# The last normalisation of a decoder block: token tile 0 scaled by one engine, after the squares of tile 1, and stored in one transfer

### What does this kernel compute?

```python
def rms_norm(x, g):
    y = x * lax.rsqrt(jnp.mean(x * x, axis=-1, keepdims=True) + NORM_EPS)
    return y * g

# ... attention branches, merged and added to x ...
h2 = rms_norm(x, norm2_g[layer])
x = x + jnp.square(jax.nn.relu(h2 @ w_up[layer])) @ w_down[layer]   # (256, 1024)
return rms_norm(x, normf_g)
```

### What was edited?

ScalarE no longer scales tile 0's first half between the squares of tile 0 and those of tile 1; it scales the whole of tile 0, 1024 channels, after the last square of tile 1, and then its half of tile 1. VectorE multiplies the whole of tile 0 by normf_g after both residual sums of tile 0 are made, where before it did so for the first half only, and it no longer scales tile 0's second half. Tile 0 is stored by one transfer of 512 KB; tile 1 is stored in two halves as before.

```diff
--- before.py
+++ after.py
@@ -334,12 +334,13 @@
                 load(DOWN_B[0], DOWN_B[1] + c)
             load(*LAST_A)
             load(*LAST_B)
-            for t in range(2):
-                for n, made in enumerate((y_first, y_second)):
-                    sp.wait_ge(made, t + 1)
-                    sp.dma_start(out_v[:, t, 512 * n:512 * n + 512], nat_b[:, t, 512 * n:512 * n + 512]
-                                 ).then_inc(y_stored, 16)
-            sp.wait_ge(y_stored, 64)
+            sp.wait_ge(y_first, 1)
+            sp.dma_start(out_v[:, 0, :], nat_b[:, 0, :]).then_inc(y_stored, 16)
+            for n, made in enumerate((y_first, y_second)):
+                sp.wait_ge(made, 2 - n)
+                sp.dma_start(out_v[:, 1, 512 * n:512 * n + 512], nat_b[:, 1, 512 * n:512 * n + 512]
+                             ).then_inc(y_stored, 16)
+            sp.wait_ge(y_stored, 48)
 
         @block.gpsimd
         def _(pool):
@@ -595,19 +596,18 @@
 
                 act.wait_ge(x3_rstd, t + 1)
                 act.wait_ge(x3_gained, t + 1)
-                nc.scalar.activation(nat_b[:, t, 0:512], nat_b[:, t, 0:512], ACT.Copy, scale=rstd[:, 6 + t:7 + t]
-                                     ).then_inc(y_first, 1)
+                part = nat_b[:, t, 0:512] if t else nat_b[:, t, :]
+                nc.scalar.activation(part, part, ACT.Copy, scale=rstd[:, 6 + t:7 + t]).then_inc(y_first, 1)
 
 
             for t in range(2):
-                if t == 1:
-                    y(0)
                 for n in range(2):
                     act.wait_ge(x3_made, 2 * t + n + 1)
                     if t or n:
                         act.wait_ge(x3_sq, 2 * t + n)
                     nc.scalar.activation(junk[:, 0:512], nat_a[:, t, 512 * n:512 * n + 512], ACT.Square,
                                          accum_out=sq[:, 2 * t + n:2 * t + n + 1]).then_inc(x3_sq, 1)
+            y(0)
             y(1)
 
         @block.vector
@@ -939,10 +939,10 @@
                                                scalar=rstd[:, 4 + t:5 + t], in1=nat_b[:, t, part],
                                                op0=ALU.mult, op1=ALU.add).then_inc(x3_made, 1)
 
-            def gained(t):
-
-                dve.wait_ge(x3_made, 2 * t + 1)
-                nc.vector.tensor_tensor(nat_b[:, t, 0:512], nat_a[:, t, 0:512], gf[:, 0:512], ALU.mult
+            def gained(t, width):
+
+                dve.wait_ge(x3_made, 2 * t + width // 512)
+                nc.vector.tensor_tensor(nat_b[:, t, 0:width], nat_a[:, t, 0:width], gf[:, 0:width], ALU.mult
                                         ).then_inc(x3_gained, 1)
 
             def y(t):
@@ -963,13 +963,12 @@
 
             x3(0, 0)
             x3(0, 1)
-            gained(0)
+            gained(0, D)
             mean(0, 0)
             mean(0, 1)
             x3(1, 0)
-            y(0)
             x3(1, 1)
-            gained(1)
+            gained(1, 512)
             mean(1, 0)
             mean(1, 1)
             y(1)
```

### What did one profiled run look like?

How to read it: one execution, slowest core, us unless ns; L and a number is a source line. 1 busy time by engine, 2 the same in 40 slices (tenths; PEclk the granted TensorE clock), 3 DMA queues, 4 the chain that set the end, 5 groups by cost and what they waited for, 6 DMA issues and landing times.

```text
span 412.4 us, 5410 instructions
## 1 busy us (share of the span) xinstructions
PE 403.7 (98%) x2112; PEld 343.9 (83%) x2112; DVE 269.8 (65%) x281; ACT 207.9 (50%) x262; POOL 45.1 (11%) x32
## 2 busy tenths in 40 slices
PE   8999999999999999999999999999999999999993
PEld 6888888887888888888888888888888888888882
DVE  5866765555877978557588588665556656655515
ACT  5875454433654654694454374444444334444414
POOL 0000770000022424200340000000000000000001
PEclk9999999999999999999999999999999999999998
DMA  8997855565435334846138259555555555550002
GB/s 312 419 418 256 304 173 195 184 226 180 165 103 176 131 102 128 332 126 219 64 103 311 98 203 319 192 205 203 192 180 172 185 189 200 203 203 0 0 0 103
DMA packets 12225, 77.07 MB, mean 187 GB/s; under 512 B 1456, under 2 KB 1712, under 8 KB 3760
## 3 DMA queue, kind: packets, MB, share of 16 engines
q1 hardware_dynamic: 12064, 76.81, 52.4%
q10 hardware_dynamic: 144, 0.02, 0.0%
HBM read 75.78 MB, written 1.05 MB: 186 GB/s over the span
## 4 chain that ended last, share of the span: by engine, by line
PE 96%; DMA 1%; issue 1%; DVE 1%; ACT 0%; POOLq 0%; POOL 0%; DVEq 0%
PE pair L988 31%; PE pair L1020 19%; PE pair L991 16%; PE heads L1213 11%; PE work L1213 5%; PE retv L1213 5%; PE pair L1049 3%; PE pair L1054 1%; DMA cols<-col_rows_dram 1%; PE heads L1081 1%; PE work L1100 1%; PE heads L1089 1%; PE work L1107 0%; PE retv L1126 0%; PE retv L1116 0%
## 5 line engine op out<-in xcount | busy, mean ns | idle before, releaser
L625 DVE TENSOR_TENSOR w_lo<-w_raw,w_hi 128x2048 fp32r<-128x2048 f32 x65 | 154.5, 2381 | 47.3 <-ACT w_hi L389 47.3
L389 ACT CAST w_hi<-w_raw 128x2048 fp32r<-128x2048 f32 x65 | 123.8, 1911 | 23.8 <-PE pair L1020 22.1
L988 PE MATMUL pair<-act_b,w_hi 128*128 128x512 f32 x320 | 80.5, 392 | 0.0
L1020 PE MATMUL pair<-w_hi,act_a 128*128 128x512 f32 x224 | 70.0, 391 | 0.0
L988 PEld LDWEIGHTS pair<-act_b,w_hi 128*128 128x128 f32 x320 | 58.1, 188 | 10.8
L988 PE MATMUL pair<-act_a,w_hi 128*128 128x512 f32 x208 | 53.8, 400 | 0.0
L1020 PEld LDWEIGHTS pair<-w_hi,act_a 128*128 128x128 f32 x224 | 42.1, 188 | 8.9
L991 PEld LDWEIGHTS pair<-act_b,w_lo 128*128 128x128 f32 x320 | 44.2, 190 | 3.5
L991 PE MATMUL pair<-act_b,w_lo 128*128 128x256 f32 x320 | 45.2, 282 | 0.0
L988 PEld LDWEIGHTS pair<-act_a,w_hi 128*128 128x128 f32 x208 | 37.7, 188 | 8.2 <-issue 1.2
L1020 PE MATMUL pair<-w_lo,act_a 128*128 128x512 f32 x112 | 43.6, 389 | 0.0
(11 more groups left out here) (123 smaller groups left out, 444.2 us busy)
## 6 DMA issues: line engine op xcount, KB each, us to landing
w_raw<-weights_dram SPq DMA_DIRECT2D x66, 1024.0 KB, 4.8
staged<-start_dram SPq DMA_DIRECT2D x4, 512.0 KB, 5.2
nat_b<-x_dram SPq DMA_DIRECT2D x2, 1024.0 KB, 10.9
w_raw<-weights_dram SPq DMA_DIRECT2D x2, 512.0 KB, 8.3
out_dram<-nat_b SPq DMA_DIRECT2D x4, 256.0 KB, 2.2
decay<-consts_dram SPq DMA_DIRECT2D x1, 512.0 KB, 10.9
nat_c<-normf_g_dram SPq DMA_DIRECT2D x1, 512.0 KB, 6.0
distance<-consts_dram SPq DMA_DIRECT2D x1, 192.0 KB, 12.0
```

Of the source, the lines that this page charges most:

```text
L389: nc.scalar.copy(w_hi[:, slot, :], w_raw[:, slot, :]).then_inc(hi_made, 1)
L625: nc.vector.tensor_tensor(w_lo[:, slot, :], w_raw[:, slot, :], w_hi[:, slot, :].bitcast(F32), ALU.subtract).then_inc(lo_made, 1)
L988: nc.tensor.matmul(into[:, :], view_hi[:, k, col:col + P], moving[:, k, :, :], start=(k == 0), stop=False)
L1020: ins = nc.tensor.matmul(pair[parity][:, t, :], moving[:, 4 * half + k, part, t * P:(t + 1) * P], w[:, k, :], start=(half == 0 and k == 0 ...
```

### What were the times without the change?

| | |
|---|---|
| time, median of 3 | 413.89 us |
| profiled execution: time, span | 414.14 us, 412.4 us |
| TensorE busy | 403.7 us (98%) |
| VectorE busy | 269.8 us (65%) |
| ScalarE busy | 207.9 us (50%) |
| GpSimd busy | 45.1 us (11%) |
| ScalarE cast, 128x2048 and 128x512 | 1.911 and 0.621 us |
| last matrix product starts, lasts | 405.26 us, 0.39 us |
| each of the four output transfers | 256 KB |

### Did it help?

Run time stayed within half a per cent, up by 0.18%.

With the change the kernel takes 414.74 us (median of 22 runs, 413.62 to 415.24), against 413.96 us before (22 runs, 412.65 to 414.65). The ratio is 1.0018, 95% interval 1.001 to 1.0025: slower by 0.4 to 1.0 us. The profiled execution took 415.06 us, with a span of 413.3 us.

The account below looks back on a forecast made before the run. The prediction took the tail, ending in the store, as the bound: 0.6 us slower from 1 MB queued at the end, less 0.1 for longer rows, so 413.89 + 0.5 = 414.4 us, range 413.7 to 415.0.

Parts of the forecast that it names:

- VectorE reaches the last residual sum 0.2 us sooner: Tail on VectorE: scaling tile 0 (0.75 us) leaves, a wider normf_g multiplication enters; last addition some 0.2 us sooner.
- the last square comes 0.12 sooner: Tail on ScalarE: the last square, at 406.86 us before, follows the tile's first square and gains about 0.12 us.
- VectorE's scaling of tile 1 starts 0.12 us sooner: End of the arithmetic: tile 1 ready to be scaled at about 408.4 us instead of 408.53.
- VectorE's multiplication of tile 0 by normf_g: VectorE, at 403.64 us before: the wider multiplication takes about 1.25 us instead of 0.68, an estimate.
- ScalarE scale tile 0 in 1.15 us from about 407.4: ScalarE behind the last square: scaling the whole of tile 0 takes about 1.15 us, until 408.55.
- Tile 0's transfer was issued at 408.86: Store of tile 0 after ScalarE's scaling: its transfer was forecast to be issued at 408.6 us.
- ScalarE's half of tile 1 at about 408.5: ScalarE after scaling tile 0: its half of tile 1 starts at about 408.5 us, no earlier than before.
- tile 0's data start 0.8 us after the start of its issue: Store of tile 0: issued at 408.6 us, its data starts about 0.8 us later, at 409.4.
- all the data take 2.7 us at 370 to 410 GB/s: Final store: all 1 MB moves in one piece in about 2.7 us, until 412.1 instead of about 411.5.
- the 0.1 us that longer rows in the transfer were to give back: Final store: longer rows in the transfer take 0.1 us off the 0.6 us slowdown.
- the sum is 0.6 us: End of the kernel: the queue of data makes it 0.6 us slower, before the credit for longer rows.
- The way in which the change would not have been slower: Final store: three transfers overlap better, so the end follows tile 1's earlier scaling, 413.7 us; no separate chance given.

### Why was the prediction right, and which term was off?

The main cause of the measured outcome is when tile 0's data moves. Before the change its 512 KB went out while the engines still worked on tile 1, mainly at 373 GB/s in the microsecond from 407 us. After it, the data waits until ScalarE has scaled the tile behind the last square, and 1 MB instead of 512 KB has to pass the DMA engines at the end of the kernel. Two runs show this from both sides. With the changed order of the engines kept and tile 0's data moved early (the residual sum, without its final norm), the kernel took 413.75 us (ratio to before 0.9996), and the end came 7.04 us after the start of the last matrix product, instead of 7.71 with the change and 7.14 before it. With the old order of the engines and tile 0's store alone held back to the same moment, it took 414.68 us (ratio 1.0013) and the end came at 7.74.

- Forecast: 414.4 us, most likely within 0.2% of before. Measured: 414.74 us, a ratio of 1.0018 (1.001 to 1.0025). The range of 413.7 to 415.0 held it.
- The prediction said that VectorE reaches the last residual sum 0.2 us sooner, and that the last square comes 0.12 sooner, since it follows the tile's first square on ScalarE. Measured from the start of the last matrix product: 0.27 and 0.12 us. VectorE's scaling of tile 1 starts 0.12 us sooner, as forecast. VectorE's multiplication of tile 0 by normf_g, twice as wide now, took 1.22 us (1.25 forecast). It made the means of tile 0 later, which cost nothing, since tile 0's factor was not needed before 407.70. But it also held back the first residual sum of tile 1, which starts 0.11 us before the last product and started 0.60 us before it in the old order. ScalarE waited 1.46 us, until this sum was made, and so started tile 1's first square only 0.11 us sooner than before. In this trace that wait sets the 0.12 us; no run changed it alone.
- The prediction let ScalarE scale tile 0 in 1.15 us from about 407.4. It took 1.13 us, from 407.70, which is 407.37 in the time of the trace before (its last product starts 0.33 us earlier). Tile 0's transfer was issued at 408.86, or 408.53 in that time, where 408.6 was forecast. Behind this long step the prediction started ScalarE's half of tile 1 at about 408.5, no earlier than before. That step missed by a little: the half started at about 408.73, or 408.40 in the time of the trace before, 0.13 us sooner than its 408.53. The trace has it start 0.10 us ahead of the end of the long one. The run with the early data, whose tail is 0.10 us shorter than before the change, shows that the long step costs nothing by itself; with the change, the queue of data hides this gain.
- The prediction let tile 0's data start 0.8 us after the start of its issue and all the data take 2.7 us at 370 to 410 GB/s. It ran from 409.7 to 412.4, at 369 to 401 GB/s in the full stretches: 0.8 and 2.7 us. The Trainium skill puts the first byte of a transfer from SyncE at about 0.6 us (page "DMA: Bandwidth & Descriptors", section "Latency and other measured facts"); this trace has 0.8, counted from the start of the issue.
- The term that was off is the 0.1 us that longer rows in the transfer were to give back; the prediction had no row for it, and no run shows it. With tile 0 cut into two transfers the end stayed at 7.71 us and the rate at 377 to 393 GB/s in the full stretches, where one transfer had 369 to 401. Without that term the sum is 0.6 us, and the traces show 0.57. The Trainium skill advises batching transfers to 1 MiB or more for the rate (same page, section "Bandwidth", under "Measured"), from measurements of loads that GpSimd issued; in these stores from SyncE, transfers of 256 KB issued back to back already kept the engines busy, and merging two of them bought nothing that shows.
- The way in which the change would not have been slower, transfers that overlap better than one after another, did not occur: no full stretch of the tail moved more than 401 GB/s, and the 1 MB took the 2.7 us.
- The medians are 0.78 us apart, where 0.5 was forecast, and the traces' tails 0.57. The interval, 0.4 to 1.0 us, holds both; whether the rest is more than the scatter of the runs stays open.

GpSimd's part stayed as it was. In the trace after, its first power runs from 405.64 to 406.19 beside a residual sum of VectorE, from 405.48 to 406.22, and its second from 408.14 to 408.70, while VectorE is idle. They took 0.55 and 0.56 us, as in the kernel before.

### What carries over to other kernels?

At the end of a kernel, read the store as a queue of data. What was stored while the engines still computed was free here, and what was made late was paid at the data rate once the queue was full (512 KB cost about 1.4 us of DMA time, of which 0.6 us showed in the end). A transfer that goes ahead of the last one may be late by as much as the DMA engines stay idle before the last data is ready: half of the tile was free here, the whole tile was not. Before an early result is put behind the critical one to save an engine 0.1 us, work out when its bytes will move.

### What did the runs show of the hardware beyond what was expected?

The cost was not in proportion to the late bytes: 256 KB late cost nothing measurable (413.68 us), 512 KB late cost the full 0.57 us of the tail. One transfer of 512 KB and two of 256 KB ended 7.71 us after the start of the last matrix product. SyncE's issue of the last transfer took 641 ns with the change and 577 with the store alone held back, against 429 before the change and 424 to 447 in the other three runs. One of these three, with tile 0 in two transfers, had as much data queued, so the length of the queue alone does not explain it, and the cause stays open. It moved no end: with 641 and with 447 ns the end is at 7.71 us.
